# adaLN scale weights loaded before the shifts, and the first group's second block normed behind the first heads, in a two-layer hybrid decoder step

## What was changed

The adaLN scale halves (4 to 7) are loaded, multiplied and finished before the shift halves. The first group's x goes straight into `xT`, by blocks: block 0 at the start, block 1 once the last shift half has landed. TensorE, VectorE and ScalarE norm only block 0 before the branches; the squares of block 1 stand behind ScalarE's first gate logits, its sums behind TensorE's first heads, its products behind VectorE's first heads. The conditioning vector and layer 0's small vectors are loaded first of all.

```diff
         def place(l, g):
             if l == 0 and g == 0:
-                place_norm(0, 0, 0)
+                place_norm(0, 0, 0, None, [0])
             place_slabs(l, g)
             for b in range(2):
+                if (l, g, b) == (0, 0, 1):
+                    place_norm(0, 0, 0, [], [1])
...
         def pool_mod_first(e):
-            for h in range(8):
+            for h in (4, 5, 6, 7, 0, 1, 2, 3):
                 pool_mod(e, 0, h)
...
+        def sp_c(e):
+            e.dma_start(out=cT, in_=dcT).then_inc(*in_c.up("c"))
+            e.dma_start(out=vec[0][:], in_=dvec[0]).then_inc(*in_c.up("vec"))
+
+        def sp_x_first(e, b):
+            c0, w = BLOCKS[0][b][0:2]
+            if b == 1:
+                t, land = slabs.of("mod", 0, 2)
+                e.wait_ge(*land.at("mod", 0, 3))
+            for k in range(8):
+                e.dma_start(out=xT[:, k, c0:c0 + w], in_=dx[0][:, k, c0:c0 + w]).then_inc(*(in_xb if b else in_x)[k].up(0, b))
...
-        def x_of(l, which):
-            return x2T if (l, which) == (0, 0) else xT
+        def x_of(l, which, g):
+            return x2T if (l, which) == (0, 0) and g > 0 else xT
...
             e.wait_ge(*nrm_dve.at(l, g, which, "t", b, k))
+            if (l, g, which) == (0, 0, 0):
+                e.wait_ge(*mod_dve.at(0, k // 2))
             e.activation(out=hT[:, k, 3 + c0:3 + c0 + pw], ...
...
             pe_heads(e, l, g, 0)
+            if not prev:
+                for k in range(8):
+                    pe_ss(e, 0, 0, 0, 1, k, 5)
             pe_lr(e, l, g, 1)
...
-            act_heads(e, l, g, 0, rest_of_h if l == 1 else None)
+            def squares_b1():
+                for k in range(6):
+                    act_sq(e, 0, 0, 0, 1, k)
+
+            act_heads(e, l, g, 0, rest_of_h if l == 1 else squares_b1 if g == 0 else None)
+            if (l, g) == (0, 0):
+                for k in (6, 7):
+                    act_sq(e, 0, 0, 0, 1, k)
+                act_rs(e, 0, 0, 0, 1)
+                for k in range(8):
+                    act_h(e, 0, 0, 0, 1, k)
             act_lr(e, l, g, 1)
...
             dve_heads(e, l, g, 0, conv_0)
+            if (l, g) == (0, 0):
+                for k in range(8):
+                    dve_t(e, 0, 0, 0, 1, k)
             dve_conv(e, l, g, 1)
...
         def run_pe(e):
             e.wait_ge(*konst.at("all"))
-            for h in range(8):
+            for h in (4, 5, 6, 7):
                 pe_mod(e, 0, h)
-            for b in range(2):
-                for k in range(8):
-                    pe_ss(e, 0, 0, 0, b, k, 4 + b)
+            for k in range(8):
+                pe_ss(e, 0, 0, 0, 0, k, 4)
+            for h in (0, 1, 2, 3):
+                pe_mod(e, 0, h)
...
         def run_dve(e):
+            e.wait_ge(*konst.at("all"))
+            e.wait_ge(*in_c.at("vec"))
+            for h in (4, 5, 6, 7):
+                dve_mod(e, 0, h)
+            for k in range(8):
+                dve_t(e, 0, 0, 0, 0, k)
+            for h in (0, 1, 2, 3):
+                dve_mod(e, 0, h)
             dve_setup(e)
-            for h in range(8):
-                dve_mod(e, 0, h)
-            for b in range(2):
-                for k in range(8):
-                    dve_t(e, 0, 0, 0, b, k)
...
         def run_sp(e):
-            sp_x(e, 0)
+            sp_c(e)
+            sp_x_first(e, 0)
             sp_setup(e)
+            sp_x_first(e, 1)
```

More of the change, by code:

```diff
@@ L284, in program @@
         in_x = [sig("in_x%d" % k, 16) for k in range(8)]
+        in_xb = [sig("in_xb%d" % k, 16) for k in range(8)]
         re_x = [sig("re_x%d" % k, 16) for k in range(8)]
@@ L368, in program, with place_norm @@
         xps = Ring([l_t[23][:, 0:192], l_t[23][:, 192:384]])
-        def place_norm(l, g, which, order=None):
-            for (k, b) in order or [(k, b) for b in range(2) for k in range(8)]:
+        def place_norm(l, g, which, order=None, blocks=range(2)):
+            for (k, b) in order if order is not None else [(k, b) for b in range(2) for k in range(8)]:
                 xbs.give(("sq", l, g, which, b, k), nrm_pe, l, g, which, b, k)
             if which < 2:
-                for b in range(2):
+                for b in blocks:
                     for k in range(8):
@@ L565, in sp_setup, with act_c @@
         def sp_setup(e):
-            e.dma_start(out=cT, in_=dcT).then_inc(*in_c.up("c"))
             for l in range(2):
-                e.dma_start(out=vec[l][:], in_=dvec[l]).then_inc(*in_vec.up("vec", l))
+                if l == 1:
+                    e.dma_start(out=vec[l][:], in_=dvec[l]).then_inc(*in_vec.up("vec", l))
                 e.dma_start(out=gn[l][:], in_=dgn[l]).then_inc(*in_vec.up("gn", l))
+        def act_c(e):
+            e.wait_ge(*konst.at("all"))
+            e.wait_ge(*in_c.at("vec"))
+            e.activation(out=scT[:], in_=cT, func=AF.Silu).then_inc(*set_act.up("sc"))
         def act_setup(e):
-            e.wait_ge(*konst.at("all"))
-            e.wait_ge(*in_c.at("c"))
-            e.activation(out=scT[:], in_=cT, func=AF.Silu).then_inc(*set_act.up("sc"))
             e.wait_ge(*in_vec.at("gn", 1))
@@ L580, in act_setup @@
                 e.activation(out=der[l][:, 0:12], in_=der[l][:, 0:12], func=AF.Ln, bias=1.0).then_inc(*set_act.up("ln", l))
-            e.wait_ge(*set_dve.at("der", 1))
         def dve_setup(e):
-            e.wait_ge(*konst.at("all"))
             e.wait_ge(*in_vec.at("gn", 1))
@@ L616, in pe_mods @@
         def pe_mods(e, l, hs, name):
-            if hs[0] == 0 and l == 0:
+            if hs[0] == 4 and l == 0:
                 e.wait_ge(*set_act.at("sc"))
@@ L659, in sp_x @@
             for k in range(8):
-                if g > 0 and k == 0:
+                if k == 0:
                     e.wait_ge(*prj_pe.at(1, g - 1, "out", 7, 1))
-                e.dma_start(out=x2T[:, k, 0:GN[g]], in_=dx[g][:, k, :]).then_inc(*in_x[k].up(g))
+                e.dma_start(out=x2T[:, k, 0:GN[g]], in_=dx[g][:, k, :]).then_inc(*in_x[k].up(g, 0))
+                in_x[k].mark(g, 1)
+        def sp_c(e):
[8 more added lines that the diff above has]
+                e.dma_start(out=xT[:, k, c0:c0 + w], in_=dx[0][:, k, c0:c0 + w]).then_inc(*(in_xb if b else in_x)[k].up(0, b))
         def sp_store_x(e, g):
@@ L693, in x_ready @@
             if which == 0 and l == 0:
-                return in_x[k].at(g)
+                return (in_xb if (g, b) == (0, 1) else in_x)[k].at(g, b)
             return prj_dve.at(0 if which == 0 else 1, g, "dn", k, b)
@@ L710, in act_sq @@
             e.wait_ge(*x_ready(l, g, which, k, b))
-            e.activation(out=xbs.of("sq", l, g, which, b, k)[:, :w], in_=x_of(l, which)[:, k, c0:c0 + w],
+            e.activation(out=xbs.of("sq", l, g, which, b, k)[:, :w], in_=x_of(l, which, g)[:, k, c0:c0 + w],
                          func=AF.Square).then_inc(*nrm_act.up(l, g, which, "sq", b, k))
@@ L730, in dve_t @@
             wait_if(e, gfs.before("t", l, g, which, b, k))
-            t = e.scalar_tensor_tensor(out=gfs.of("t", l, g, which, b, k)[:, :pw], in0=x_of(l, which)[:, k, c0:c0 + pw], scalar=At[:, k, 0:1],
+            t = e.scalar_tensor_tensor(out=gfs.of("t", l, g, which, b, k)[:, :pw], in0=x_of(l, which, g)[:, k, c0:c0 + pw], scalar=At[:, k, 0:1],
                                        in1=rs[:, :pw], op0=MUL, op1=MUL)
@@ L741, in dve_t @@
                     wait_if(e, gfs.before("ts", l, g, which, k2))
-                    op = e.tensor_tensor(out=tmp[:, :sw], in0=x_of(l, which)[:, k2, c0 + pw:c0 + w], in1=rs[:, pw:w], op=MUL)
+                    op = e.tensor_tensor(out=tmp[:, :sw], in0=x_of(l, which, g)[:, k2, c0 + pw:c0 + w], in1=rs[:, pw:w], op=MUL)
                     op.then_inc(*nrm_dve.up(l, g, which, "ts", k2))
@@ L1229, in dve_conv @@
                 wait_if(e, XCs.before(l, g, u, ci))
-                if (l, u) == (0, 0) and ci == 0:
+                if (l, u) == (0, 0) and g > 0 and ci == 0:
                     e.wait_ge(*nrm_dve.at(l, g, 0, "free", 1))
@@ L1939, in run_act @@
         def run_act(e):
+            act_c(e)
+            for k in range(8):
+                act_sq(e, 0, 0, 0, 0, k)
+            act_rs(e, 0, 0, 0, 0)
             act_setup(e)
-            for b in range(2):
-                for k in range(8):
[L1943 to L1948, removed]
+            for k in range(8):
+                act_h(e, 0, 0, 0, 0, k)
+            e.wait_ge(*set_dve.at("der", 1))
             for g in range(NG):
@@ L1958, in run_dve @@
         def run_dve(e):
-            dve_setup(e)
-            for h in range(8):
-                dve_mod(e, 0, h)
-            for b in range(2):
-                for k in range(8):
-                    dve_t(e, 0, 0, 0, b, k)
+            e.wait_ge(*konst.at("all"))
+            e.wait_ge(*in_c.at("vec"))
+            for h in (4, 5, 6, 7):
+                dve_mod(e, 0, h)
+            for k in range(8):
+                dve_t(e, 0, 0, 0, 0, k)
+            for h in (0, 1, 2, 3):
```

(2 more changed lines are left out.)

## The program it belongs to

```python
def _rmsnorm(x, g):
    r = lax.rsqrt(jnp.mean(x * x, axis=-1, keepdims=True) + NORM_EPS)
    return x * r * g

def _layer(x, c, h0, conv_buf, S0, ffn_buf, p, reset_first):
    mod = (jax.nn.silu(c) @ p['ada_w'] + p['ada_b'])[:, None, :]
    sh1, sc1, g1, sh2, sc2, g2 = jnp.split(mod, 6, axis=-1)
    h = _rmsnorm(x, p['norm_mix_g']) * (1 + sc1) + sh1
    m, new_conv, h_last, S_fin = _mixer(h, conv_buf, h0, S0, p, reset_first)
    x = x + g1 * m
    h = _rmsnorm(x, p['norm_ffn_g']) * (1 + sc2) + sh2
    f, new_ffn = _ffn(h, ffn_buf, p)
    return x + g2 * f, ...

def _mixer(h, conv_buf, h0, S0, p, reset_first):
    z = h @ p['w_in']                    # D_MODEL 1024 -> 8208 columns
    xl, gl, q, k, v, og, lr, mga, mgb = _split_in(z)
    # xl: causal conv + RG-LRU; q, k, v, lr: gated linear attention; then merge and output projection
    ...
```

## Where the time went without the edit

| | |
|---|---|
| time, median of 3 runs (lowest, highest) | 3401.32 us (3397.81, 3483.53) |
| profiled execution | 3404.01 us, span of its slowest core 3402.5 us |
| spans of the cores | 3366.6 to 3402.5 us |
| busy, share of the span | TensorE 84%, VectorE 57%, ScalarE 48%, GpSimd 14% |
| chain that ended last, by engine | TensorE 59%, VectorE 11%, DMA 11%, ScalarE 8%, issue 8% |

### Its profile

One profiled execution on the slowest core, in us unless ns is written; L12 is line 12 of the kernel. 1 busy time (PEld: TensorE's weight loads), 2 busy tenths in 40 slices (PEclk: granted clock), 3 DMA queues, 4 the chain that ended last, 5 costly groups with the idle time before them and its releaser, 6 DMA issues.

```text
span 3402.5 us, 58479 instructions; the slowest of 8 cores (3366.6 to 3402.5 us)
## 1 busy us (share of the span) xinstructions
PE 2868.3 (84%) x17960; PEld 1663.2 (49%) x17960; DVE 1942.4 (57%) x4126; ACT 1624.3 (48%) x3239; POOL 462.4 (14%) x762
## 2 busy tenths in 40 slices
PE   3887999887999988899987799987568898666898
PEld 1444556444555544455544455544236664333566
DVE  2676364577356568446368636456752746574374
ACT  3764242677144378334368424456341536543252
POOL 2121001022000012100012100002310000231000
PEclk9999999999999999999999999998779998877999
DMA  8574769474674542555643366454537574444754
GB/s 156 99 112 80 136 108 169 79 127 73 130 146 86 119 82 57 99 110 101 141 74 65 72 127 124 85 120 97 143 90 153 106 139 104 90 137 103 140 96 96
DMA packets 115230, 371.51 MB, mean 109 GB/s; under 512 B 12048, under 2 KB 59376, under 8 KB 100336
## 3 DMA queue, kind: packets, MB, share of 16 engines
q0 software_dynamic: 51456, 284.88, 47.8%
q1 hardware_dynamic: 63472, 82.90, 7.8%
HBM read 615.33 MB, written 37.25 MB: 192 GB/s over the span
## 4 chain that ended last, share of the span: by engine, by line
PE 59%; DVE 11%; DMA 11%; ACT 8%; issue 8%; POOL 1%; DVEq 1%; ACTq 0%; SPq 0%; POOLq 0%
PE ps L512 35%; PE ps L1849 9%; DMA R<-w_mg 5%; PE ps L1602 4%; PE ps L1681 3%; PE ps L920 3%; DVE R L1238 2%; PE ps L1190 2%; DMA o_gl<-GF 1%; ACT xT L1279 1%; DVE R L1233 1%; PE ps L705 1%; DVE R L1334 1%; DMA GF<-sg_s 1%; DMA slab<-ada_t 1%
## 5 line engine op out<-in xcount | busy, mean ns | idle before, releaser
L512 PE MATMUL ps<-hT,slab 128*128 128x384 bf16 (+4 forms) x8192 | 1372.1, 327 | 155.4 <-ACT xT L1267 27.9
L512 PEld LDWEIGHTS ps<-hT,slab 128*128 128x128 bf16 x8192 | 804.6, 100 | 700.8 <-issue 257.8
L1800 DVE SCALAR_TENSOR_TENSOR GF<-ps,vecs,GF 128x384 f32<-128x384 f32 (+1 forms) x528 | 301.8, 573 | 211.4 <-ACT GF L1768 142.7
L1849 PE MATMUL ps<-U,slab 128*128 128x384 bf16 (+1 forms) x2112 | 335.8, 318 | 1.3 <-DVE GF L1800 0.8
L1768 ACT ACTIVATE GF<-ps,vecs 128x384 f32<-128x384 f32 (+1 forms) x264 | 171.5, 651 | 315.1 <-PE ps L512 313.8
L1627 DVE SCALAR_TENSOR_TENSOR GF<-GF,ps 128x384 f32<-128x384 f32 (+1 forms) x192 | 101.3, 531 | 368.1 <-PE ps L1602 305.9
L1583 ACT ACTIVATE GF<-ps 128x384 f32<-128x384 f32 (+1 forms) x192 | 87.7, 475 | 416.7 <-PE ps L512 345.2
L1238 DVE SCALAR_TENSOR_TENSOR R<-ps,vecs,R 128x384 f32<-128x384 f32 (+1 forms) x432 | 247.6, 573 | 47.6 <-DVE R L1242 1.4
L711 ACT ACTIVATE xb<-xT 128x384 bf16<-128x384 f32 (+1 forms) x192 | 96.3, 504 | 362.3 <-DVE xT L1657 300.3
L1849 PEld LDWEIGHTS ps<-U,slab 128*128 128x128 bf16 x2112 | 206.4, 98 | 120.1 <-issue 3.9
L1657 DVE SCALAR_TENSOR_TENSOR xT<-ps,modT,xT 128x384 f32<-128x384 f32 (+1 forms) x192 | 109.7, 572 | 261.4 <-PE ps L1849 217.1
(11 more groups left out here) (197 smaller groups left out, 3560.9 us busy)
## 6 DMA issues: line engine op xcount, KB each, us to landing
slab<-w_up POOLq DMA_DIRECT2D x66, 1024.0 KB, 9.3
slab<-w_dn POOLq DMA_DIRECT2D x48, 704.0 KB, 7.2
slab<-w_qv POOLq DMA_DIRECT2D x32, 1024.0 KB, 10.8
slab<-w_ab POOLq DMA_DIRECT2D x48, 640.0 KB, 7.8
slab<-w_xl POOLq DMA_DIRECT2D x24, 992.0 KB, 9.7
slab<-w_gl POOLq DMA_DIRECT2D x24, 992.0 KB, 13.5
R<-w_mg POOLq DMA_DIRECT2D x36, 512.0 KB, 11.6
GF<-sg_s SPq DMA_DIRECT2D x64, 256.0 KB, 3.6
```

The costliest lines, as they stand in the source:

```text
L512: mm = e.matmul(out[:, :w], lhsT=wv[:, k, col0:col0 + 128], rhs=src[:, k, c0:c0 + w], start=k == 0, stop=k == kc - 1)
L1800: op = e.scalar_tensor_tensor(out=cv[:, :pw], in0=ps[:, j:j + pw], scalar=wj, in1=cv[:, :pw], op0=MUL, op1=ADD)
L1849: mm = e.matmul(ps[:, :w], lhsT=wv[:, k, :], rhs=actT[g][:, k, c0:c0 + w], start=k == 0, stop=k == 21)
```

## Expected

It took DMA engines to bound the start up to about 71 us, then TensorE. A 7.5 us pause less 0 to 3.5 gained gave about 5.5: 3401.3 + 5.5 = 3407 us, range 3392 to 3415 in 8 cases of 10.

## Measured

Run time went up by 0.94%.

The changed kernel is slower: median 3448.95 us against 3407.74, ratio of the undisturbed runs 1.0094 (interval 1.0066 to 1.0123). In some executions of either kernel the cores of one die, or of both, ran at a lower granted clock and the time was longer; the medians include these, the ratio leaves them out. Within 2%, but above the range of the prediction (3392 to 3415) and some six times the change that it forecast.

The account below looks back on a forecast made before the run.

Parts of the forecast that it names:

- Where the change acts, and the way it goes: First 90 us: only TensorE's arrival at the second block's low-rank matmul (86.27 us before) counts; later stages pass delay on.
- The early start is spent waiting for slabs: First matmul on normalised data starts perhaps ten or more us earlier, but TensorE then waits for q, k and V slabs.
- the V slab held the first V matmul before: The 3.81 us wait before the first V matmul (75.54 us) was for the V slab, though the row names VectorE.
- 0 to 3.5 us gained at the V matmul: First V matmul comes 0 to 3.5 us earlier, as the bytes ahead of the V slab stay the same.
- The pause behind the heads: Second block's norm, between first heads and that block's low-rank matmul, leaves TensorE nothing to do: some 7.5 us added.
- The sums and handoffs: Part of the second block's norm behind the first heads, put at about 1 us.
- what the rows had given: Profile terms for block 1's norm: logarithm 0.56, exponential 0.48, eight products 4.29, last bias about half a us.
- The sum: At the second block's low-rank matmul: 7.5 less 0 to 3.5, about 5.5 us later, passed on to the end.
- The rival it named: V slab not the hold at 75.54: heads move up some 15 us, pause takes 7.5, time near 3394; no chance given.

## Looking back

### Why the prediction was wrong

**The main cause.** TensorE reaches the first matmul of the second block, its low-rank matmul, 19.7 us later than before (105.1 us against 85.4, means of the eight cores). Three things of the change make up this delay. With x of the second block loaded at once instead of late, the matmul started at 99.9 us: late x is worth 5.2 us. With that block also normed ahead of the branches instead of behind the first heads, it started at 91.6 us: the norm's new place is worth 8.3 us, the largest part. The remaining 6.2 us are weight slabs that land later. With x and the norm put back like this, and everything else of the change kept (scale weights first, x in the residual's place), the kernel took 0.9999 of the time before (0.9981 to 1.0018), against 1.0094 for the change, and 1.0059 when it was timed again. In the time the norm's place is clear of the noise (1.0051 with x at once, 0.9999 with the norm moved as well); late x is not (1.0051, interval 1.0028 to 1.0074, overlaps both timings of the change) and rests on the place of the matmul, which moved on every core. The norm's place was in the forecast, at 7.5 us; the other two parts were not.

**Where the change acts, and the way it goes: right, but a delay is not passed on one to one.** The prediction said that only the arrival of TensorE at the second block's low-rank matmul counts and that later stages pass a delay on. The changed kernel is 19.7 us behind there, 24.4 us behind at the start of the second layer, and 30.5 us behind at the end of the first profile. A part of that growth belongs to this one execution, in which cores 4 to 7 had a low TensorE clock: cores 0 to 3 were 24.8 us behind at the end, and all cores of the repeat 25.3 us; timed again the loss was 0.59%, about 20 us, and the two intervals overlap. With x and the norm put back, the 6.2 us of late slabs were 3.2 us at the second layer and could not be seen in the time.

**The early start is spent waiting for slabs: right.** Normalised data was there at 44.5 us instead of 57.5 on the slowest cores, and TensorE then waited for the xl0, q and k slabs. That the V slab held the first V matmul before was right too: on two other cores of the kernel before, the profile names its DMA for the same wait (4.21 and 4.02 us), as on core 4:

```profile
75.78 2.71 PE L920 MATMUL ps<-slab,hT 128*128 128x512 bf16 x8 [4.21 <-DMA slab<-w_qv]
```

**0 to 3.5 us gained at the V matmul: wrong in sign, and the step that failed.** It came 10 us later (85.4 us against 75.1, means). The prediction counted bytes ahead of the V slab and found them unchanged. It did not ask who waits for the x that moved. ScalarE works its list in order, the squares of block 1 stand between the first and the second head's gate logits, and x, issued from 40 us on beside five slabs, was still landing at 81 us: one of its eight tiles of 192 KB, issued at 43.9 us, took 37 us. TensorE waited 11.02 us for those logits. With the squares put behind the heads that wait was gone, but the V matmul still came at 81.2 us, now waiting for its slab; with x loaded at once it came at 80.1. So of the 10 us, 4 to 5 are ScalarE's wait for x, and 5 to 6 are the slabs, which are late too. After such waits the clock was lower too: on the slowest core the granted clock was 0.50 (the 1.2 GHz level) from 68 to 84 us, after TensorE had stood still for 5.42 us before the k head and through the wait of 11.02, and the sixteen head matmuls before the V matmul took 4.35 us instead of 2.79.

x came in tile by tile, ScalarE's squares on the slowest core starting at 68.27, 75.01 and 81.27 us, while the slabs streamed. The Trainium skill says on the page "DMA: Bandwidth & Descriptors", section "Issuing engines are not separate DMA queues", that transfers run on the same 16 DMA engines and interleave whoever started them. The trace agrees: the k slab let TensorE go on at 68.23 us and the next tile of x let ScalarE go on at 68.27.

**Why the slabs are late is only partly shown.** xl0 takes the buffer of the shift parts 0 and 1, which are now multiplied third: it was issued at 40.6 us instead of 26.4, with all other slabs behind it. Part of that is a wait of 7.15 us of TensorE for VectorE to leave the PSUM bank with block 0's sums, which the prediction did not see. The first line is from the kernel before, the other two from the changed one:

```profile
26.39 0.56 POOL L599 DMA_DIRECT2D slab<-w_xl  x1 [9.83 <-PE ps L632]
...
39.03 1.95 PE L636 MATMUL ps<-scT,slab 128*128 128x17 bf16 x64 [7.15 <-DVE GF L749]
...
40.59 0.56 POOL L602 DMA_DIRECT2D slab<-w_xl  x1 [24.03 <-PE ps L636]
```

But with those sums in another bank, x loaded at once and its second block normed ahead of the branches, the V matmul, which waited for its slab, came only 0.8 us sooner (79.7 us against 80.5 with the bank as it was). About 4.6 us are left. In that kernel the DMA engines were nearly full between 36 and 50 us (busy share 0.97 by the profile's count, mean of the cores; 1.05 before and 0.72 with the bank as it was), so a gap in the queue is about 1 us of it. The same bytes took more engine time: the packets of the two main queues up to 84 us took 74.2 us of the 16 engines' time instead of 71.0 (means of the cores). On core 1, before and then with the sums in the other bank (queue, packets, MB, share of the 16 engines from 0 to 84 us):

```profile
q0 software_dynamic: 2192, 9.45, 67.4%
q1 hardware_dynamic: 1872, 3.74, 16.5%
...
q0 software_dynamic: 2192, 9.45, 70.9%
q1 hardware_dynamic: 3024, 3.75, 18.3%
```

The queue with x moves the same bytes in more packets, as x comes in pieces of half the size, and took 1.5 us of the 3.2 (means). Why the slabs' own packets (q0) take 1.8 us more is not shown, and no run tried the new order of the adaLN weights by itself.

**The pause behind the heads: right in kind, too small.** Forecast 7.5 us (its terms add up to 7.8), measured 9.9 us from the end of the heads to the low-rank matmul, on the slowest core and as the mean of all. The sums and handoffs were put at about 1 us. They hold a wait of 1.33 us for VectorE to free the bank and 1.88 us of sums before a last wait of 6.70 us, in which logarithm, exponential, products and biases took what the rows had given. With the norm ahead of the branches instead, where TensorE waits for slabs anyway, the pause vanished and the second low-rank matmul came 8.3 us sooner.

**The sum.** Forecast: 7.5 less 0 to 3.5. Measured as means of the cores: 10.3 us at the V matmul, and 9.4 us behind it (from there to the second low-rank matmul took 19.7 us, 10.3 before), together the 19.7 us. The rival it named (heads that move up by 15 us) did not occur.

### What to carry to other kernels

When a load is moved later, look for the first instruction in each engine's list that waits for it and ask what stands behind that instruction; counting bytes ahead of the slab that is awaited is not enough, and neither is it without the time at which that slab's load can be issued. Work that stands in a stretch where an engine waits for transfers anyway can be free there, as the norm was; moved to a place where that engine has nothing else in its list, it costs its whole latency. The length of such a pause includes the buffers and banks that the moved work must first get.

### What the runs showed of the hardware

In the first profile of the changed kernel cores 4 to 7 were granted a TensorE clock of 0.79 to 0.80 between 100 and 200 us, while cores 0 to 3 had 0.95 to 0.96; before that stretch both halves had gone through the same waits. It is no mixture of the levels 1.2 and 2.4 GHz: on each of cores 4 to 7 the granted clock was 0.81 in seven of the eight stretches of 10 us from 120 to 200 us. A group of 48 V matmuls took 12.78 us there (core 5, at 161.80 us) and 10.52 us at a clock of 1.00 (same core, at 716.11 us). Run again, the same program had 0.91 to 0.95 on all cores between 100 and 200 us. A stretch like that in one profile is no property of the program.
